# A second expert's down weights loaded ahead, and the final norm's weights loaded last

**Profile.** The page is one execution under the profiler, slowest core; times in us unless marked ns, Lnnn a source line. Parts: engine busy times, 40 slices in busy tenths (PEclk is TensorE's granted clock), DMA queues, the critical chain, the costliest instruction groups (busy, mean ns, idle before and its releaser), DMA issues.

```text
span 615.0 us, 7379 instructions
## 1 busy us (share of the span) xinstructions
PE 556.7 (91%) x2682; PEld 291.0 (47%) x2682; DVE 202.3 (33%) x641; ACT 143.6 (23%) x361; POOL 56.9 (9%) x87
## 2 busy tenths in 40 slices
PE   4999999999999999899999799999798768679893
PEld 2844446644576654444556666533333213225441
DVE  1210333335555543434566941121000001001137
ACT  3200223223433452324222212121101102011102
POOL 3100000000000000000000130211201111110103
PEclk8999999999999999999899989999988979889999
DMA  8279991200007001460034769999999999999984
GB/s 310 74 222 353 370 347 59 68 1 1 1 1 311 33 1 69 189 255 36 0 105 155 260 245 404 357 407 413 420 418 418 416 417 417 420 416 378 413 319 188
DMA packets 50067, 148.92 MB, mean 242 GB/s; under 512 B 9214, under 2 KB 21518, under 8 KB 41972
## 3 DMA queue, kind: packets, MB, share of 16 engines
q1 hardware_dynamic: 41212, 140.05, 58.9%
q0 software_dynamic: 4464, 8.10, 3.5%
q10 hardware_dynamic: 4360, 0.36, 0.5%
HBM read 140.36 MB, written 16.29 MB: 255 GB/s over the span
## 4 chain that ended last, share of the span: by engine, by line
PE 72%; DMA 18%; DVE 3%; issue 2%; SPq 2%; ACT 1%; POOL 1%; DVEq 0%; POOLq 0%; ACTq 0%
PE bank_P L947 18%; DMA ring<-in_w_up_dram 14%; PE bank_S L1178 9%; PE bank_P L1055 8%; PE bank_P L958 7%; PE bank_S L986 5%; PE bank_T L1003 3%; PE bank_P L951 2%; PE bank_O L1023 2%; PE bank_P L1242 2%; PE bank_S L1156 2%; PE bank_O L1242 2%; DMA ring<-y_scratch 2%; DMA xo<-in_x_dram 2%; DMA y_scratch<-hrow,dest 1%
## 5 line engine op out<-in xcount | busy, mean ns | idle before, releaser
L947 PE MATMUL bank_P<-hT,ring 128*128 128x512 f32 x256 | 119.9, 601 | 0.0
L758 ACT ACTIVATE sc<-sc,negmax 128x128 f32<-128x128 f32 (+3 forms) x80 | 44.3, 554 | 96.2 <-DVE negmax L1533 96.2
L947 PEld LDWEIGHTS bank_P<-hT,ring 128*128 128x128 f32 x256 | 44.8, 190 | 46.2 <-issue 44.7
L1533 DVE CUSTOM_DVE_ANT_0 sc<-bank_S,gb 128x128 f32<-128x128 f32 (+3 forms) x80 | 36.3, 488 | 76.6 <-PE bank_S L986 37.0
L1178 PE MATMUL bank_S<-ring,lnb 128*64 128x512 f32 x192 | 46.1, 636 | 13.2 <-issue 13.2
L1055 PE MATMUL bank_P<-ring,xo 128*128 128x512 f32 x112 | 53.8, 614 | 0.0
L1178 PE MATMUL bank_S<-ring,pt 128*64 128x512 f32 x160 | 40.9, 671 | 14.1 <-DMA ring<-in_w_up_dram 14.1
L958 PE MATMUL bank_P<-ring,hT 128*128 128x256 f32 x192 | 47.9, 394 | 3.7 <-ACT hT L707 3.7
L1697 DVE COPY sc<-bank_S 128x256 f32<-128x256 f32 x16 | 6.8, 423 | 126.0 <-PE bank_S L1186 126.0
L707 ACT ACTIVATE pt<-bank_T 128x128 f32<-128x128 f32 (+3 forms) x64 | 27.3, 430 | 63.0 <-PE bank_T L1003 62.6
L958 PEld LDWEIGHTS bank_P<-ring,hT 128*128 128x128 f32 x192 | 35.7, 196 | 13.2 <-issue 5.1
(11 more groups left out here) (241 smaller groups left out, 631.7 us busy)
## 6 DMA issues: line engine op xcount, KB each, us to landing
ring<-in_w_up_dram SPq DMA_DIRECT2D x30, 1024.0 KB, 18.7
ring<-in_w_down_dram SPq DMA_DIRECT2D x29, 1024.0 KB, 21.5
ring<-in_w_gate_dram SPq DMA_DIRECT2D x28, 1024.0 KB, 14.0
ring<-in_w_in_dram SPq DMA_DIRECT2D x11, 1024.0 KB, 12.0
ring<-in_w_out_dram SPq DMA_DIRECT2D x4, 1024.0 KB, 10.9
y_scratch<-junk SPq DMA_DIRECT2D x1, 4096.0 KB, 16.6
ring<-y_scratch SPq DMA_DIRECT2D x8, 512.0 KB, 8.6
gb<-table_scratch SPq DMA_DIRECT2D x3, 1024.0 KB, 6.7
```

The lines of the kernel that those rows point to most:

```text
L758: act.activation(e, e, ACT.Exp, bias=negmax[:, t:t + 1], scale=-1.0, accum_out=lsum[:, t:t + 1]).then_inc(s_exp, 1)
L947: last = pe.matmul(o[:], w[:, step, (g % 2) * P:(g % 2 + 1) * P], hT[:, step, :], start=(step == 0), stop=(step == KC - 1))
L1533: dve.tensor_tensor_reduce(sc[:, t % 4, 0:nk], sbank[t % 2][:, 0:nk], bias, -1.0, 3e38, ALU.add, ALU.min, negmax[:, t:t + 1]).then_inc(s_b ...
```

**Timings so far.**

| what | before |
|---|---|
| time, median of 3 runs | 615.39 us (614.9 to 619.28) |
| profiled execution, its own time | 616.87 us |
| its span | 615.0 us |
| TensorE matmul busy | 556.7 us (91%) |
| VectorE busy | 202.3 us (33%) |
| ScalarE busy | 143.6 us (23%) |
| GpSimd busy | 56.9 us (9%) |
| read from DRAM, written | 140.36 MB, 16.29 MB |
| share of the chain that ended last | PE 72%, DMA 18%, DVE 3% |

**Computes.**

```python
def hier_moe(h, ...):                         # t: 512 x 1024
    g_logits = t @ w_group + b_group          # top-1 of 4 groups
    g_idx = jnp.argmax(g_logits, axis=-1)
    e_logits = ...                            # the 8 experts of that group
    top_v, top_i = lax.top_k(e_logits, 2)
    comb = g_w * jax.nn.softmax(top_v, axis=-1)
    ...
    for e in range(N_EXPERTS):
        hid = jax.nn.silu(t @ w_gate[e]) * (t @ w_up[e])
        out = out + combine[:, e:e + 1] * (hid @ w_down[e])

def reference(x, ...):
    h = rmsnorm(x, ln1)
    x = x + hybrid_mixer(h, ...)
    x = x + hier_moe(rmsnorm(x, ln2), ...)
    return rmsnorm(x, ln_f)
```

**Modification.** Expert 5's down weights get a home of their own, `gb[:, 0]`, half of which held the comparisons (`spread`) and the other half `lnfb`; they are loaded once the last slots are turned. Pair (1, 0)'s down loads then both run one round ahead (experts 8 and 9), and the single load of pair (2, 0) goes. `lnfb` is loaded behind the rows read back. The first tile's four value products come in one piece, with its turns ahead of the second tile's norm; the zeros of `xg` are written before the last tile's `ln2` root; the last tile's quarter turn `h2Tq` and the first half of its routing product move in among the output projection; `rank` of tile 2 is copied ahead of its comparison.

```diff
-    plan = [("ln1", 0), ("ln1", 1), ("hT", 0)]
+    plan = [("ln1", 0), ("hT", 0), ("ln1", 1)]
     for i in range(NT):
         values = project(A, (4 + i // 2,))[i % 2 * KC // 2:(i % 2 + 1) * KC // 2]
-        plan += values[0:2]
+        ahead = 2 if i else KC // 2
+        plan += values[0:ahead]
         plan += [("ln1", i + 2)] if i + 2 < NT else []
         plan += [("hT", i + 1)] if i + 1 < NT else []
-        plan += values[2:]
+        plan += values[ahead:]
...
                 between = half(1)[5 * len(half(1)) // KC:]
+                if i == NT - 1:
+                    between = between[0:2] + [("h2Tq", i)] + between[2:4] + [("route0", i)] + between[4:]
...
-    plan += [("h2Tq", last), ("h2T", last, 1), ("gain", last), ("slot", last - 1, 0), ("route", last, 0), ("ln2", last),
+    plan += [("h2T", last, 1), ("gain", last), ("slot", last - 1, 0), ("ln2", last),
...
-        spare_down = gb[:, 1, :, :].rearrange("p a b -> p (a b)").rearrange("p (a n) -> p a n", a=FT)
+        spare_down = [gb[:, 1 - z, :, :].rearrange("p a b -> p (a b)").rearrange("p (a n) -> p a n", a=FT) for z in range(2)]
...
# SyncE
-            sp.dma_start(lnfb, ln_f.rearrange("(a n) -> a n", a=1).to_broadcast([P, D])).then_inc(s_lnfb, 16)
             for i in range(NT):
                 sp.dma_start(x2[:, i, :], x[0, i * P:(i + 1) * P, :]).then_inc(s_xres[i], 16)
...
             load_spare(sp, 1, 0)
+            sp.wait_ge(s_rfull, R_AT[("slot", NT - 1, 1)] + 1)
+            sp.dma_start(spare_down[1], expert_chunks(EARLY[1], 0)[2][1]).then_inc(s_sparedn, 16)
...
-            def pair_down(it, j, ahead=False, only=range(2)):
+            def pair_down(it, j, ahead=False):
                 sp.wait_ge(s_down, 2 * it + (j - 1))
-                for z in only:
-                    load_down(sp, 4 * it + (2 * j + z) + (4 if ahead and z == 0 else 0), (2 * j + z + 2) % 4)
+                for z in range(2):
+                    load_down(sp, 4 * it + (2 * j + z) + (4 if ahead else 0), (2 * j + z + 2) % 4)
...
             pair_gate_up(2, 1, 4)
-            pair_down(2, 0, only=(1,))
             pair_gate_up(3, 0, 5)
...
                 sp.dma_start(ybuf[i][:, k, :], y_d[r0:r0 + P, :]).then_inc(s_yg[2 * i + k], 16)
+            sp.dma_start(lnfb, ln_f.rearrange("(a n) -> a n", a=1).to_broadcast([P, D])).then_inc(s_lnfb, 16)
...
# GpSimd
                     i = item[1]
+                    if i == NT - 1:
+                        pool.wait_ge(s_score, len(parts))
+                        pool.wait_ge(s_onorm, 4 * NT)
+                        pool.memset(xg, 0.0).then_inc(s_xzero, 1)
                     pool.wait_ge(s_sq2, i + 1)
...
-            pool.wait_ge(s_score, len(parts))
-            pool.memset(xg, 0.0).then_inc(s_xzero, 1)
...
# TensorE
                 if early:
-                    pe.wait_ge(s_sparedn, 16)
-                    pe.wait_ge(s_wdn[3], 16 * it + 16)
+                    pe.wait_ge(s_sparedn, 32)
...
-                        pe.wait_ge(s_wdn[b], 16 * it + (0 if b == 2 and not first else 16))
+                        pe.wait_ge(s_wdn[b], 16 * it + (0 if b >= 2 and not first else 16))
...
-                            w = lastdown[z] if final else spare_down if early and z == 0 else down(b)
+                            w = lastdown[z] if final else spare_down[z] if early else down(b)
...
# VectorE, rank
+                    if i == NT - 2:
+                        dve.tensor_copy(rank[:, i, :], o[:, 0:E]).then_inc(s_rempty, 1)
                     if i:
                         dve.wait_ge(s_rfull, R_AT[("slot", i - 1, 0)] + 1)
                     compare(0, 4 if i == NT - 1 else E)
-                    dve.tensor_copy(rank[:, i, :], o[:, 0:E]).then_inc(s_rempty, 1)
+                    if i != NT - 2:
+                        dve.tensor_copy(rank[:, i, :], o[:, 0:E]).then_inc(s_rempty, 1)
```

More of the change, by code:

```diff
@@ L501, in _ @@
                     sp.wait_ge(s_biased, len(parts))
-                    sp.dma_start(spare_down, expert_chunks(EARLY[0], 0)[2][1]).then_inc(s_sparedn, 16)
+                    sp.dma_start(spare_down[0], expert_chunks(EARLY[0], 0)[2][1]).then_inc(s_sparedn, 16)
                     sp.wait_ge(s_pv, n_pv)
@@ L1081, in _ @@
                     last.then_inc(s_tfull, 1)
-                elif kind == "route":
-                    i, z = item[1:]
+                elif kind in ("route", "route0"):
+                    i, z = item[1], item[2] if kind == "route" else 0
                     k = R_AT[("route", i)]
```

**Forecast.** From about 413 us on, where expert weights stream, the kernel was taken as bound by its DMA queue, not TensorE. 615.4 us less 2.6 us for the removed load, all else 0, gave 612.8 us, range 610.5 to 615.2.

**Outcome.** Change in run time: -0.46%.

| what | before | after |
|---|---|---|
| median of 20 runs | 616.8 us (614.85 to 619.33) | 614.18 us (611.29 to 617.61) |
| ratio of after to before | 1 | 0.9954, 95% interval 0.9936 to 0.9972 |
| profiled execution, its own time and span | 616.87 us, 615.0 us | 611.29 us, 609.5 us |

A forecast was written before the change was run, and what follows sets the result against it.

The forecast's parts named there:

- one term of 2.6 us: Weight stream from about 413 us: removing the 1.05 MB down load lets the loads behind it land 2.6 us earlier.
- The failed step: Reordered first tile, earlier zeros, `h2Tq` and `route0`: off the chain or filling waits, 0, uncertain by 1 us each way.
- The second missed term: Last tile's `h2Tq` and `route0`: off the chain or filling waits, given 0, uncertain by 1 us each way.
- The last norm's weights at the end: `lnfb` behind the rows read back, landing at 604.9 us, before it is wanted: cost 0.
- The forecast margin: At the end, `lnfb` should come 0.5 us before the first output product wants it.

**Why the time came out as predicted, and which steps did not.**

The prediction was 612.8 us, from 615.4 us and one term of 2.6 us; the median was 614.18 us, and the ratio 0.9954 stands for 2.8 us. The size agrees, but not by the road that was forecast: two terms that were set to zero are as large as the one that was counted, and the part that decides the outcome is one of them.

**The main cause is the first tile's order.** Changed alone, it took the kernel before to a ratio of 0.9951, 3.0 us; the whole change with this part alone undone measured 1.0003. ScalarE takes its items in order. Before the change it waited 5.09 us for tile 1's input and then did tile 1's norm, while tile 0's turns, finished at 10.57 us, stood uncopied until 13.15 us; TensorE idled 3.71 us for the copies and was granted 0.66 of its clock in 10:20. With the copy put first, the first product starts 3.2 us earlier and the clock stays at 1.00. By the timelines the last tile's turns come 3.5 us earlier, of which about 1.7 us are idle time filled and about 1.5 us, by estimate, the clock. The Trainium skill, page "TensorE: Matmul & The Clock Gate", section "What's actually happening", has a TensorE that was idle run at 1.2 GHz, half of its full clock; the trace agrees, with 8 products in 3.78 us before and 16 of the same size in 3.72 us after.

**The failed step** is the sentence that gave the reordered first tile, the earlier zeros, the turn and the half product 0, "off the chain" or filling waits, with 1 us of doubt each way. The first tile's part missed by 3.0 us. The page of before had the sign of it, in TensorE's busy tenths and its clock over 40 slices:

```profile
PE   4999999999999999899999799999798768679893
PEclk8999999999999999999899989999988979889999
```

TensorE was busy for 4 tenths of the first slice, at 8 tenths of its clock, and for 9 tenths of nearly every slice of the first half behind it. There a lead at the start is kept: up to the first load after those of expert 0 it takes 250.6 to 250.7 us in the three profiled kernels with the new order and 253.3 to 254.5 us in the five without.

**The second missed term is the turn and the half product, moved in among the output projection, which cost 2.6 to 2.9 us.** With these two put back and all else kept, the kernel measured 0.9908, 5.7 us less than before, against 2.8 us for the whole change; by the two profiles the stretch from the store of tile 2's rows to the gate loads is 2.6 us shorter. Among the products, the two make the last tile's last add 1.5 us later, so its rows are stored later, and the first gather waits for that store: it starts 7.1 to 7.2 us after the store is issued in both. Before the change the gather waited for the routing's result, but that came only some 0.3 us behind the store, so a faster routing had no more than this to win. Counted from the store of tile 2's rows, the first expert products start 1.9 us later than with the two put back (32.6 against 30.8 us). The clock adds to that: in the whole change those 64 products take 7.88 us at a granted clock of 0.90, with the two put back 7.13 us at 1.00. The earlier zeros shorten one step of the routing: VectorE's add of a constant to 16 columns of the slots, a `tensor_scalar`, took 1.75 us before, under GpSimd's 1.80 us of zeros, and 0.18 us after. The Trainium skill, page "SBUF — State Buffer", section "Who interferes with whom", says that a `tensor_scalar` can enter a two-port mode, and that in it VectorE and GpSimd shut each other out for a whole instruction. The trace agrees: the two ended within 0.1 us of each other (348.7 us). In time it gives little: with the turn and the half product put back, the stretch from the store of tile 2's rows to the gate loads took 32.8 us, against 33.1 to 33.3 us in the four kernels whose routing work is as before. No run changed the zeros, or the earlier copy of `rank`, alone.

**The load moved**, expert 5's down weights taken out of the weight stream and loaded ahead of it, was the term that was counted, at 2.6 us. Its mechanism shows: in each of the four profiled kernels that keep the old load TensorE waits 1.24 to 3.23 us for weights near 430 us, in none of the four that move it, and from the gate loads to the rows read back it takes 2.5 us less on average (222.4 against 224.9 us). By time, the load moved alone, with the last norm's weights at the end, gave 1.4 us (ratio 0.9977, 0.9958 to 0.9996), whose interval just takes in 2.6 us. The term may have been a little too large; these runs do not settle it, since one of the kernels with the old load took at least 2.3 us longer there than the other three, without which the difference is 1.9 us.

**The last norm's weights at the end** were forecast to cost nothing, and did: moved alone, they measured 1.0007. They were issued at 588.14 us and landed 10.6 us later, at 598.7 us, 1.2 us before VectorE's first output product at 599.98 us. The forecast margin was 0.5 us, though its own figures (605.6 and 604.9 us) give 0.7; over the five profiles that load them there the margin is 0.4 to 1.2 us, so the step held, but narrowly.

So the sum as it came out, by the parts alone: 3.0 us gained by the first tile's order, 1.4 us by the load moved, 1.3 us (0.2 to 2.4) lost by all the work around the last routing together: 3.1 us, against 2.8 us measured. That the size agrees with the 2.6 us forecast is luck: the counted term came out at 1.4 us, and two terms set to zero, 3.0 us gained and 1.3 to 2.9 us lost, largely cancelled.

**What to carry to other kernels.**

Where engines walk one list in order, look in the first slice for an engine that stands at an item whose input has not come, with a ready item behind it: at the head of a chain bound by TensorE such a swap is worth the idle time of TensorE that it fills (here 1.7 of 3.7 us, not the 5.09 us that ScalarE waited) and what the lower clock behind that idle time took (about 1.5 us). Before work is put into a gap ahead of the end of a stage, find what the next stage waits for, and what comes second: here the routing's result came last by only 0.3 us, then the store of the rows, which the inserted work held back. And a total that agrees with a forecast proves no term of it; undo the parts one by one.

**What the runs showed of the hardware.**

- The same instructions can be granted another clock from one execution to the next. In two of eight profiles the clock was at two thirds or less in part of 255:265, which took 3.0 us; the profile of the kernel with only the first tile's order changed has a span of 614.7 us and hides its 3.0 us of gain. The times of the kernel before lie in two groups of about that distance (of 35 runs, 23 at 614.8 to 616.5 us and 12 at 617.6 to 619.6 us); that such a fall makes the second group is not shown.
- In the profiles of the three kernels that load the last norm's weights near 251 to 254 us the clock fell to about 0.7 in 295:300, and in the five others it did not (43.5 instead of 45.2 us from the store of tile 0's rows to that of tile 2's). The 5.5 us between the profiles of before and after hold these 1.7 us. Moving that load alone removed the fall in its profile and not the time (1.0007). Why the two go together stays open.
- A VectorE `tensor_scalar` of 128 x 16 took 1.75 us under a GpSimd fill of 128 x 2048, and 0.18 us without it.
